# Both ends of a two-layer decoder kernel rebuilt: first pieces by operand part, output as token rows

**Profiler page.** The page is one execution under the profiler, slowest core; times in us unless marked ns, Lnnn a source line. Parts: engine busy times, 40 slices in busy tenths (PEclk is TensorE's granted clock), DMA queues, the critical chain, the costliest instruction groups (busy, mean ns, idle before and its releaser), DMA issues.

```text
span 1305.6 us, 26013 instructions
## 1 busy us (share of the span) xinstructions
PE 1283.2 (98%) x10282; PEld 1275.5 (98%) x10282; DVE 866.7 (66%) x1076; ACT 644.5 (49%) x830; POOL 49.8 (4%) x43
## 2 busy tenths in 40 slices
PE   6999999999999999999999999999999999999997
PEld 6999999999999999999999999999999999999996
DVE  7666556857776776665566665568667767866654
ACT  5444445545656454444454444455456565544441
POOL 2000001000000010000010000010000000000000
PEclk9999999999999999999999999999999999999999
DMA  7555555553334455555545555545533445655561
GB/s 270 193 172 170 179 176 175 169 168 136 130 116 143 163 172 182 177 177 178 176 163 182 174 175 177 177 162 182 174 131 128 138 154 173 201 191 185 175 197 57
DMA packets 61216, 219.29 MB, mean 168 GB/s; under 512 B 6992, under 2 KB 8144, under 8 KB 61008
## 3 DMA queue, kind: packets, MB, share of 16 engines
q1 hardware_dynamic: 60704, 217.53, 49.9%
q10 hardware_dynamic: 432, 0.59, 0.2%
HBM read 217.04 MB, written 1.05 MB: 167 GB/s over the span
## 4 chain that ended last, share of the span: by engine, by line
PE 97%; DVE 2%; ACT 1%; DMA 1%; issue 0%; DVEq 0%; SPq 0%
PE bank L930 30%; PE bank L929 30%; PE bank L931 30%; PE bank L1148 1%; PE bank L1176 1%; PE bank L1131 1%; PE bank L1163 1%; PE bank L1040 1%; DMA raw<-stream 1%; DVE w_lo L557 0%; PE bank L1023 0%; PE bank L1047 0%; PE bank L943 0%; PE bank L1138 0%; DVE xg L565 0%; PE bank L1041 0%
## 5 line engine op out<-in xcount | busy, mean ns | idle before, releaser
L557 DVE TENSOR_TENSOR w_lo<-raw,w_hi 128x1024 fp32r<-128x1024 f32 x408 | 511.8, 1261 | 283.7 <-ACT w_hi L364 278.3
L929 PE MATMUL bank<-xh,w_hi 128*128 128x272 f32 (+1 forms) x2240 | 645.1, 288 | 12.3 <-DVE xl L571 11.8
L364 ACT ACTIVATE w_hi<-raw 128x1024 fp32r<-128x1024 f32 x408 | 428.6, 1057 | 448.3 <-PE bank L931 442.5
L930 PE MATMUL bank<-xl,w_hi 128*128 128x272 f32 (+1 forms) x2240 | 642.1, 287 | 0.0
L931 PE MATMUL bank<-xh,w_lo 128*128 128x272 f32 (+1 forms) x2240 | 640.3, 286 | 0.0
L929 PEld LDWEIGHTS bank<-xh,w_hi 128*128 128x128 f32 x2240 | 423.2, 189 | 13.5 <-DVE xl L571 10.4
L930 PEld LDWEIGHTS bank<-xl,w_hi 128*128 128x128 f32 x2240 | 421.7, 188 | 0.2
L931 PEld LDWEIGHTS bank<-xh,w_lo 128*128 128x128 f32 x2240 | 421.6, 188 | 0.0
L929 PE MATMUL bank<-gh,w_hi 128*128 128x272 f32 (+1 forms) x1024 | 292.9, 286 | 0.0
L930 PE MATMUL bank<-gl,w_hi 128*128 128x272 f32 (+1 forms) x1024 | 292.1, 285 | 0.0
L931 PE MATMUL bank<-gh,w_lo 128*128 128x272 f32 (+1 forms) x1024 | 291.9, 285 | 0.0
(11 more groups left out here) (162 smaller groups left out, 639.8 us busy)
## 6 DMA issues: line engine op xcount, KB each, us to landing
raw<-stream SPq DMA_DIRECT2D x408, 512.0 KB, 3.3
table<-tables SPq DMA_DIRECT2D x1, 1424.0 KB, 8.0
out<-h SPq DMA_DIRECT2D x4, 256.0 KB, 2.4
h<-tokens ACTq DMA_DIRECT2D x2, 272.0 KB, 5.8
h<-tokens SPq DMA_DIRECT2D x2, 272.0 KB, 6.3
rv_gb<-squares SPq DMA_DIRECT2D x1, 384.0 KB, 8.3
square<-squares SPq DMA_DIRECT2D x1, 128.0 KB, 7.6
gain<-gains ACTq DMA_DIRECT2D x1, 28.0 KB, 4.8
```

What stands on the lines that cost most here:

```text
L364: eng.activation(w_hi[:, slot, :], raw[:, slot, :], ACT.Copy).then_inc(hi_ready, 1)
L557: eng.tensor_tensor(w_lo[:, slot, :], raw[:, slot, :], w_hi[:, slot, :].bitcast(F32), ALU.subtract).then_inc(lo_ready, 1)
L929: pe.matmul(out, wh, hi, start=first, stop=False)
L930: pe.matmul(out, wh, lo, start=False, stop=False)
```

**Starting point.**

- time, median of 3 runs: 1307.37 us (1307.32 to 1307.45)
- the profiled execution's own time / its span: 1307.37 us / 1305.6 us
- TensorE matmul (PE) busy: 1283.2 us, 98%
- VectorE (DVE) busy: 866.7 us, 66%
- ScalarE (ACT) busy: 644.5 us, 49%
- GpSimd (POOL) busy: 49.8 us, 4%
- DMA: 219.29 MB, mean 168 GB/s
- mean granted TensorE clock: 0.998

**Computes.**

```python
def rmsnorm(x, g):
    r = lax.rsqrt(jnp.mean(x * x, axis=-1, keepdims=True) + EPS)
    return x * r * g

def swiglu(x, w_gu, w_down):
    a, b = jnp.split(x @ w_gu, 2, axis=-1)
    return (jax.nn.silu(a) * b) @ w_down

for l in range(DEPTH):                                   # DEPTH = 2, D_MODEL = 1024, D_FF = 2816
    h = h + 0.5 * swiglu(rmsnorm(h, ffn1_norm[l]), ffn1_w_gu[l], ffn1_w_down[l])
    h = h + mixer(rmsnorm(h, mix_norm[l]), w_in[l], ret_gn[l], w_ret_proj[l], w_sb_proj[l], w_out[l], pos, valid)
    h = h + 0.5 * swiglu(rmsnorm(h, ffn2_norm[l]), ffn2_w_gu[l], ffn2_w_down[l])
h = rmsnorm(h, final_norm)
return h[:, CHUNK:]                                      # the 256 real tokens
```

**Modification.** Nothing of the 408 pieces changes. At the start, the norm weights lie in one array ahead of the tokens, and arrive with the first pair of chunks; the first piece comes as two halves, and pieces 0 and 1 are ordered ahead of the chunks of pairs 2 and 3. For these two pieces TensorE goes through blocks in passes: all high by high of some blocks, then all rest by high, then all high by rest, each pass with its own wait. Three matmuls on zeros precede them. The squares of the first norm are made after the third weight split, and their sum is taken two pieces later. In every norm `xg` is gone: ScalarE makes `xh` from h with the weight as its scale, chunk by chunk, and VectorE makes `xl` from h in one operation. The layer loop is written out. At the end the last piece finishes its two banks one after the other; the last sum of squares is taken per token as a 128 x 1 column; h times the last norm weight is transposed on TensorE to token rows, which VectorE and ScalarE scale and four transfers store. The diff, cut to its core:

```diff
...
-        h = sb("h", [P, DC, T])
+        gain_h = sb("gain_h", [P, GAINS + DC * T])
+        gain = gain_h[:, 0:GAINS].rearrange("p (n c) -> p n c", c=DC)
+        h = gain_h[:, GAINS:].rearrange("p (c t) -> p c t", t=T)
...
+        hg = rg[:, :, 0:SEQ]
+        out_tok = rv[:, :, :]
+        last_squares = act
...
-            with eng.Fori(0, DEPTH - 1) as l:
+        def layers(layer):
+            for l in range(DEPTH):
                 layer(l)
-            layer(DEPTH - 1)
...
             def load_h(p):
-                sp_.dma_start(h[:, 2 * p:2 * p + 2, :], h_in[:, 2 * p:2 * p + 2, :]).then_inc(h_loaded[p], 16)
-            load(0, 0)
-            load_h(1)
+                c0, c1 = GAINS + 2 * p * T, GAINS + 2 * (p + 1) * T
+                sp_.dma_start(gain_h[:, c0:c1], h_in[:, c0:c1]).then_inc(h_loaded[p], 16)
+            sp_.dma_start(raw[:, 0, 0:HALF], stream[0, :, 0:HALF]).then_inc(raw_first, 16)
+            sp_.dma_start(raw[:, 0, HALF:], stream[0, :, HALF:]).then_inc(raw_ready[0], 16)
             load(1, 1)
+            load_h(2)
             load_h(3)
             load(2, 2)
             load(3, 3)
...
-            for p in (0, 1, 3, 2):
-                if p < PAIRS - 1:
-                    sp_.wait_ge(out_ready, p + 1)
-                else:
-                    sp_.wait_ge(last_out, 1)
-                sp_.dma_start(h_out[:, 2 * p:2 * p + 2, :], h[:, 2 * p:2 * p + 2, N_META:T]).then_inc(out_stored, 16)
-            sp_.wait_ge(out_stored, 16 * PAIRS)
+            sp_.wait_ge(out_ready, 1)
+            sp_.dma_start(h_out[0:P, 0:4 * P], out_tok[:, 0, 0:4 * P]).then_inc(out_stored, 16)
+            sp_.wait_ge(out_ready, 2)
+            sp_.dma_start(h_out[P:2 * P, 0:4 * P], out_tok[:, 1, 0:4 * P]).then_inc(out_stored, 16)
+            sp_.wait_ge(out_stored, 16 * 4)
...
-            layers(pool, layer)
-            for p in range(1, PAIRS - 1):
-                add_squares(3 * DEPTH, p)
-            pool.wait_ge(r_ready, 3 * DEPTH + 1)
-            pool.wait_ge(scaled_out, DC)
-            pool.tensor_tensor(h[:, DC - 2:DC, N_META:T], h[:, DC - 2:DC, N_META:T], twice(r, N_META),
-                               ALU.mult).then_inc(last_out, 1)
+            layers(layer)
+            add_squares(3 * DEPTH, 1)
...
             def hi_of_h(rnd, p, q0):
-                c = 2 * p
-                eng.wait_ge(x_scaled, rnd * DC + (c + 2))
-                eng.activation(xh[:, c:c + 2, q0:T], xg[:, p % 2, :, q0:T], ACT.Copy).then_inc(xh_ready, 1)
+                for c in (2 * p, 2 * p + 1):
+                    eng.activation(xh[:, c, q0:T], h[:, c, q0:T], ACT.Copy, scale=gain[:, rnd, c:c + 1]).then_inc(xh_ready, 1)
...
+                for c in (DC - 2, DC - 1):
+                    eng.wait_ge(h_new, rnd * PAIRS + (c - DC + 2))
+                    eng.activation(last_squares[:, c - DC + 2, q0:T], h[:, c, q0:T], ACT.Square).then_inc(last_sq, 1)
...
-            eng.dma_start(h[:, 0:2, :], h_in[:, 0:2, :]).then_inc(h_loaded[0], 16)
-            eng.dma_start(gain[:, :, :], gains).then_inc(gains_in, 16)
+            for p in range(2):
+                c0, c1 = (GAINS + 2 * p * T if p else 0), GAINS + 2 * (p + 1) * T
+                eng.dma_start(gain_h[:, c0:c1], h_in[:, c0:c1]).then_inc(h_loaded[p], 16)
             eng.preload_act_table_set("sqrt_and_others")
-            eng.dma_start(h[:, 4:6, :], h_in[:, 4:6, :]).then_inc(h_loaded[2], 16)
-            for j, pairs in enumerate([[0], [1], [2, 3], []]):
-                split_hi(j, j, first=True)
-                for p in pairs:
-                    hi_of_h(0, p, 0)
-                    eng.wait_ge(h_loaded[p], 16)
-                    squares_of_h(0, p, 0)
+            eng.wait_ge(raw_first, 16)
+            eng.activation(w_hi[:, 0, 0:HALF], raw[:, 0, 0:HALF], ACT.Copy).then_inc(hi_first, 1)
+            eng.wait_ge(h_loaded[0], 16)
+            hi_of_h(0, 0, 0)
+            eng.wait_ge(raw_ready[0], 16)
+            eng.activation(w_hi[:, 0, HALF:], raw[:, 0, HALF:], ACT.Copy).then_inc(hi_ready, 1)
+            eng.wait_ge(h_loaded[1], 16)
+            hi_of_h(0, 1, 0)
+            split_hi(1, 1, first=True)
+            eng.wait_ge(h_loaded[2], 16)
+            hi_of_h(0, 2, 0)
+            eng.wait_ge(h_loaded[3], 16)
+            hi_of_h(0, 3, 0)
+            split_hi(2, 2, first=True)
+            squares_of_h(0, 0, 0)
+            squares_of_h(0, 1, 0)
+            split_hi(3, 3, first=True)
+            squares_of_h(0, 2, 0)
+            squares_of_h(0, 3, 0)
             eng.wait_ge(pads_ready, 1)
-            layers(eng, layer)
-            rms(3 * DEPTH, N_META)
+            layers(layer)
+            eng.wait_ge(tok_ms, 1)
+            eng.activation(r[:, 0:2], ms[:, 0:2], ACT.Sqrt).then_inc(tok_rms, 1)
+            for i in range(2):
+                eng.wait_ge(tok_r, 1)
+                eng.wait_ge(turned, 2 * i + 2)
+                eng.activation(out_tok[:, i, 4 * P:], bank[:, 2 * i + 1, :], ACT.Copy, scale=ms[:, i:i + 1]).then_inc(out_halves, 1)
+                eng.wait_ge(out_halves, i + 1)
+                eng.dma_start(h_out[i * P:(i + 1) * P, 4 * P:], out_tok[:, i, 4 * P:]).then_inc(out_stored, 16)
...
-            def scale_h(rnd, p, q0):
-                if not (isinstance(rnd, int) and rnd == 0 and p < 2):
-                    eng.wait_ge(x_ready, rnd * PAIRS + (p - 1))
-                for c in range(2):
-                    eng.tensor_scalar(xg[:, p % 2, c, q0:T], h[:, 2 * p + c, q0:T], gain[:, bass.ds(rnd, 1), 2 * p + c],
-                                      None, ALU.mult).then_inc(x_scaled, 1)
+            def lo_of_chunk(rnd, c, q0, done):
+                eng.wait_ge(xh_ready, rnd * DC + (c + 1))
+                eng.scalar_tensor_tensor(xl[:, c, q0:T], h[:, c, q0:T], gain[:, rnd, c:c + 1], xh[:, c, q0:T].bitcast(F32),
+                                         ALU.mult, ALU.subtract).then_inc(done, 1)
             def lo_of_h(rnd, p, q0):
-                c = 2 * p
-                eng.wait_ge(xh_ready, rnd * PAIRS + (p + 1))
-                eng.tensor_tensor(xl[:, c:c + 2, q0:T], xg[:, p % 2, :, q0:T], xh[:, c:c + 2, q0:T].bitcast(F32),
-                                  ALU.subtract).then_inc(x_ready, 1)
+                lo_of_chunk(rnd, 2 * p, q0, x_half)
+                lo_of_chunk(rnd, 2 * p + 1, q0, x_ready)
...
-                    eng.wait_ge(sq_ready, rnd * PAIRS + (p + 1))
-                    for k in (c, c + 1):
-                        eng.tensor_scalar(h[:, k, q0:T], h[:, k, q0:T], gain[:, rnd, k:k + 1], None,
-                                          ALU.mult).then_inc(scaled_out, 1)
+                    eng.wait_ge(h_new, (rnd - 1) * PAIRS + (p + 1))
+                    gain_of(rnd, c)
+                    gain_of(rnd, c + 1)
                 else:
-                    eng.wait_ge(h_new, (rnd - 1) * PAIRS + (p + 1))
-                    scale_h(rnd, p, q0)
                     lo_of_h(rnd, p, q0)
+            def gain_of(rnd, c):
+                eng.tensor_scalar(hg[:, c, :], h[:, c, N_META:T], gain[:, rnd, c:c + 1], None, ALU.mult).then_inc(gained, 1)
+            def last_pair(rnd, n):
+                for i, c in enumerate((DC - 2, DC - 1)):
+                    if i == 0:
+                        eng.wait_ge(last_half, 1)
+                    else:
+                        eng.wait_ge(piece_done, n + 1)
+                    eng.scalar_tensor_tensor(h[:, c, N_META:T], bank[:, 6 + i, N_META:T], 0.5, h[:, c, N_META:T],
+                                             ALU.mult, ALU.add).then_inc(h_new, 1)
+                    eng.wait_ge(h_new, (rnd - 1) * PAIRS + (PAIRS + i))
+                    gain_of(rnd, c)
...
-            eng.wait_ge(gains_in, 16)
-            for p in range(PAIRS):
-                eng.wait_ge(h_loaded[p], 16)
-                scale_h(0, p, 0)
-                if p == 0:
-                    split_lo(0, 0)
-                lo_of_h(0, p, 0)
-                if p == 1:
-                    split_lo(1, 1)
+            eng.wait_ge(hi_first, 1)
+            eng.tensor_tensor(w_lo[:, 0, 0:HALF], raw[:, 0, 0:HALF], w_hi[:, 0, 0:HALF].bitcast(F32),
+                              ALU.subtract).then_inc(lo_first, 1)
+            eng.wait_ge(h_loaded[0], 16)
+            lo_of_chunk(0, 0, 0, x_half)
+            lo_of_chunk(0, 1, 0, x_ready)
+            eng.wait_ge(hi_ready, 1)
+            eng.tensor_tensor(w_lo[:, 0, HALF:], raw[:, 0, HALF:], w_hi[:, 0, HALF:].bitcast(F32),
+                              ALU.subtract).then_inc(lo_ready, 1)
+            eng.wait_ge(h_loaded[1], 16)
+            lo_of_h(0, 1, 0)
+            split_lo(1, 1)
+            eng.wait_ge(h_loaded[2], 16)
+            lo_of_h(0, 2, 0)
+            eng.wait_ge(h_loaded[3], 16)
+            lo_of_h(0, 3, 0)
             split_lo(2, 2)
             split_lo(3, 3)
             eng.wait_ge(squares_in, 32)
             eng.tensor_copy(square_r[:, 0:C_NEG], square[:, :]).then_inc(masks_ready, 1)
```

(162 more changed lines are left out.)

**Estimate beforehand.** The prediction took TensorE, busy for 98% of the span, to bound the kernel. From 1307.37 us it subtracted 7.2 us at the start and 3.4 us at the tail, giving 1296.8 us, range 1294.2 to 1300.2 us.

**Effect.** Run time stayed within half a per cent, down by 0.42%.

| | before | after |
|---|---|---|
| time, median of 5 runs each | 1307.32 us (1306.97 to 1307.45) | 1301.94 us (1300.68 to 1302.31) |
| ratio, 95% interval | | 0.9958 (0.9943 to 0.9972) |
| profiled execution's own time / span | 1307.37 / 1305.6 us | 1302.11 / 1299.8 us |
| start of the third piece's first matmul | 20.75 us | 12.83 us |
| from there to the start of the last main matmul | 1272.54 us | 1276.98 us |

The kernel is 5.4 us faster, half of the forecast. The start gained 7.9 us and the tail 2.3 us, but the middle, which works through the same 406 pieces, became 4.4 us longer.

What follows compares the result with a forecast made beforehand.

Steps and rivals of the forecast that it cites:

- Direction: Whole kernel: faster by over 0.2% with chance 0.95, within 0.2% 0.03, slower 0.02.
- Start: Ahead of the third piece: VectorE's queue sets the pace, third piece near 13.5 us instead of 20.75, 7.2 us gained.
- The inner part: Five inner norms and layer loop: no long TensorE wait there, so leaving out `xg` and writing out the loop moves almost nothing.
- Tail: Behind the last main matmul's start: about 9 us after the change instead of 12.3 us, 3.4 us gained.
- The rival that was named: Five inner norms: finer handoffs make TensorE wait some 2.5 us each; with a poor start 1310 us; slower overall 0.02.

Runs made afterwards that it cites:

- the kernel with only the operands put back: Changed kernel with 32 unused bytes between h and `xh`, so `xh`, `xl`, `gh`, `gl` return to a multiple of 256 bytes while h stays moved: 1298.26 us.

**Why the prediction was half right.**

**Direction: right.** The kernel became faster, 1307.32 to 1301.94 us (ratio 0.9958). The forecast was 1296.8 us with a range of 1294.2 to 1300.2 us, and the result lies 1.7 us above that range.

**Start: right in size, not in what sets it.** The forecast had the first matmul near 6.5 us and the third piece near 13.5 us instead of 20.75, a gain of 7.2 us. Measured: 6.17 us and 12.83 us, a gain of 7.9 us. VectorE was counted as setting the pace, but its third `w_lo` began at 11.40 us and ended at 12.63 us, before the piece, and TensorE waited for nothing there: its own 48 matmuls took until 12.83 us. The three matmuls on zeros, for which the forecast counted nothing, are what kept them at full pace; without them the third piece started at 14.84 us, its `w_lo` having ended at 12.77 us.

**The inner part: this is the step that failed.** The prediction said that since TensorE waits for nothing at the inner norms, leaving out `xg` and writing out the loop "should move the end by almost nothing", and it carried the middle, from the third piece to the last main matmul, over unchanged. That sentence holds for the two changes it names: TensorE waits for nothing at the inner norms after the change either. What failed is the term behind it. The price of everything else that the change does to the middle, the new place of the buffers and the new order around the first pieces, was put at nothing without a reason. The middle became 4.4 us longer (1272.5 to 1277.0 us). The main cause, some 3.5 us of it, is the placement of buffers: packing the norm weights ahead of the tokens moved h and TensorE's moving operands by 224 bytes, off a multiple of 64. From the start of one matmul to the next it then took 125.3 instead of 125.0 ns in a stretch with 272 columns and 118.1 instead of 117.2 ns in one with 256. With 32 bytes of padding added to the change, and nothing else, the time fell from 1301.94 to 1297.38 us and the middle from 1277.0 to 1273.3 us. The same 224-byte move made alone in the kernel before slowed it from 1307.30 to 1311.01 us, a 32-byte move to 1311.09 us, while with a 64-byte move it took 1307.28 us (the kernel before ran at 1306.99 us beside the last two). With the padding, the kernel is 0.6 us above the forecast of 1296.8 us and inside its range. The 408 pieces of 24 matmuls each, 9792 in all, multiply what a row of one of them cannot show.

The other 0.9 us are new gaps in the first 20 us behind the third piece's start that were not foreseen. The largest, 0.73 us, is read from the rows and was not tested by a run of its own: the squares of the first norm were put later in ScalarE's queue, where they wait 0.52 and 1.64 us for GpSimd, and hold up the weight split of the fifth piece behind them. It is gone in the kernel without matmuls on zeros, where TensorE comes to that piece 2.0 us later. Another 0.31 us lies at a piece whose `w_lo` VectorE ended at 32.2 us; what delayed it stays open.

**Tail: near in size, with a path that was partly wrong.** The forecast was about 9 us behind the last main matmul, 3.4 us less than before. Measured: 10.0 us in the changed kernel and 8.8 us with the padding. The forecast had the last h, its square and then 0.8 us of column sums, together 1.9 us, ahead of the root and reciprocal (0.8 us) and the transposes (3 us). In fact TensorE is busy all through with the column sums of all squares, 3.3 us from the start of the last main matmul to their end, and then with the transposes, 3.5 us on the path; the three tiny steps run beside these and cost nothing. The last scaling (0.7 us) and the last store (2.4 us, forecast 2.5) are close to the forecast. That the sum missed by only 1 us is in part luck: 1.4 us too little up to the end of the column sums and 0.5 too little for the transposes stand against 0.8 us for steps that are off the path.

Most of what differs between the two kernels in the tail goes with the clock. In the changed kernel the granted clock fell from the 2.4 to the 1.2 GHz level (1.00 to 0.52 for the stretch from 1292 us) while TensorE did 128 x 1 column sums. The column sums took 2.98 us and the sixteen transposes 3.65 us; with the clock up, in the padded kernel, they took 2.57 and 1.95 us. The last store gave 0.6 us of this back (2.4 us from its issue to the end of the span, 3.0 us in the padded kernel). The sum assumed one duration for items that have two.

**The rival that was named** (inner handoffs making TensorE wait 2.5 us at each norm) did not occur. A slower middle did come, by a way that wasn't named. The gain of 5.7 us in the span is then, rounding aside, 7.9 from the start plus 2.3 from the tail, less 3.5 for slower matmuls and 0.9 for the new gaps.

**What to carry to other kernels.**

When a change packs, drops or reorders on-chip buffers in a kernel bound by TensorE, work out how far the matmul operands move and keep the move a multiple of 64 bytes, the smallest that cost nothing here; then compare the mean step between matmuls at full clock, not only the waits. A share of "100% busy" hid 3.5 us here. In a tail made of small TensorE work, price it at both clock levels. What is taken off the first wait should be followed to the next one: the matmuls on zeros spared 2.0 us ahead of the third piece, of which 0.7 us went straight into the wait ahead of the fifth, and the whole time did not change (1301.96 us without them, 1301.94 us with them; the tail, where the clock fell earlier with them, took the rest).

**What the runs showed of the hardware.**

- **Placement changes the pace of a matmul.** Moves by 32 and 224 bytes gave steps of 125.3 and 118.1 to 118.2 ns, moves by 64 and 256 bytes 125.0 and 117.1 to 117.3 ns. Sorted by what the matmul reads, the steps grow by 0.2 ns (`xh`, `xl`) and 0.5 ns (`gh`, `gl`) with 272 columns, and by 1.0 ns (`xh`, `xl`) and not at all (`gh`, `gl`, 118.3 and 118.2 ns) with 256, in the kernel before against its copy with the 224-byte move. Putting back `xh` and all buffers behind it, but not h, is enough. That it is TensorE's own read of `xh`, `xl`, `gh` and `gl` that slows is the natural reading; no run has only one of them moved, and why `gh` and `gl` with 256 columns are spared, or by what mechanism the others slow down, stays open. The weights lie ahead of h and were never moved. The absolute addresses are not in the trace either, only how far they moved. The Trainium skill (SBUF — State Buffer, section Operand start alignment) asks that an fp32 operand start at a multiple of 4 bytes and says that this is "about legality, not speed". By that rule every placement here is allowed, and the measured price of the slow ones is 3.7 us to 4.1 us in 1307.
- **Pace at either clock level.** With 272 columns a matmul took 0.226 us in the first passes of the kernel without matmuls on zeros (four in 0.90 us) and 0.125 us later. The profile gives a granted clock of 1.00 for that stretch too (6.5 to 11 us), so there the level is read from the pace alone; in the tails the rows show both, the transposes at 0.23 us each where the clock is 0.50 and at 0.12 us where it is 1.00. The Trainium skill (TensorE: Matmul & The Clock Gate, section Wait — 56ns, not 53.3ns?) gives the distance of back-to-back matmuls as the columns over 1.2 GHz while the array is cold; worked out from that, an estimate of 226.7 ns for 272, which the trace bears out. Its rule for the warm array, columns over 2.4 GHz plus about 2.5 ns, makes an estimate of 115.8 ns for 272 and 109.2 ns for 256; the trace, in which every matmul has its own weight load, has 125.0 and 117.2 ns, and the measurement decides.
- **The clock can fall while TensorE is fully busy.** In the changed kernel it fell at about 1292.1 us, during the column sums, with TensorE busy for 2.00 of 2.00 us; in the kernel with only the operands put back it fell at about 1288.5 us, again during the column sums (0.64 in the stretch from 1288 to 1290 us, busy 2.00 of 2.00 us). In the padded kernel it stayed up past the end of the transposes (1.00 until 1292 us). The tail takes 10.0 us in the first two and 8.8 us in the last, of the order of the spread in the changed kernel's own times (1300.68 to 1302.31 us). That this is what spreads them was not shown, as one execution of each is profiled; the mean granted clock on record for each does not sort them (1.000 for both the fastest and the slowest). Why the clock fell at one time in one kernel and later in another stays open.
